# Halved inputs, folded squares, and inverse roots applied late in a one-layer streaming encoder

## The chip, the cores and the metric

One Trainium2 chip, all 8 cores. Each core runs the same program on its own 128 of the 1024 prompt tokens and its own one of 8 decode streams (16 tokens); there is no exchange between cores. The time is in device microseconds, that of the slowest core. Engines in the profile: PE is TensorE (PEld its weight loads), DVE VectorE, ACT ScalarE, POOL GpSimd, SP the engine that issues the transfers.

## What is computed

The reference, cut to what matters here (depth 1, model width 1024, 16 heads of 64 in 4 key/value groups, feed-forward 2816):

```python
def mixer_inputs(x, norm_w, w_in, q_norm_w, k_norm_w):
    xn = rms_norm(x, norm_w)
    h, gb, gc, q, k, v, g_conv, g_attn = jnp.split(xn @ w_in, SPLITS, axis=-1)
    q = rms_norm(q.reshape(b, t, N_KV_HEADS, GROUP, HEAD_DIM), q_norm_w)
    k = rms_norm(k.reshape(b, t, N_KV_HEADS, HEAD_DIM), k_norm_w)
    ...
# causal 3-tap convolution of gc*h, times gb; windowed attention of q over k, v with a sink per head:
#   s = q.k * HEAD_DIM**-0.5; p = softmax([s, sink]) without the sink's column; o = p @ v
# x = x + (sigmoid(g_conv) * y_conv + sigmoid(g_attn) * y_attn) @ w_out
# x = x + (silu(xn2 @ w_gate) * (xn2 @ w_up)) @ w_down,  xn2 = rms_norm(x)
```

A root-mean-square norm divides each token by the root of the mean of its squares, so its inverse root is one number per token; that of the query norm is one per token and head.

## The kernel before

A core holds 274 columns of x (128 of the halo, 16 decode, 2 of the convolution's prefix, 128 own; 146 of them, MC, are needed beyond the keys and values), with the features in 8 tiles of 128 on the partitions. The weights are streamed as 63 units of 1 MB through 5 buffers (`raw`), in a fixed order written out in the program of each engine: unit 0 the keys, units 1 to 4 the queries (two feature tiles each), unit 5 the values, from unit 6 (`U_MIX`) the mixer's h, C, B and gate, from 26 the output projection, from 30 the feed-forward, from 52 the down projection. SP issues a unit's load when the unit five before it has been used.

Units 0 to 5 are multiplied in float32 directly: `key_unit`, `whole_tile` and `v_unit`, two passes for each matmul. From unit 6 each weight is split in a high part (ScalarE, line 573, three units ahead) and a low part (VectorE, line 728, two units ahead), and TensorE does two matmuls for each tile (lines 368 and 370). Units alternate between two pairs of PSUM banks, and a unit waits until the unit two before it has been read (`bank_read`).

Each engine walks over the units n in the same order; `between(2*n + t)` puts work in after tile t of unit n: the sums of squares, the roots, and the six units of attention (`score`, `transposes`, `values`), each six half-units after the one before, the first after unit 6.

Before the change x and the key weights arrive in quarters. `xw` is x times the norm's weight; keys and queries are multiplied from `xw` and scaled afterwards by the inverse root of the token (`rms1`), while the values are multiplied from the normalised x. The squares of x are reduced over the 8 tiles by one VectorE reduction (line 739) and summed over the partitions by a matmul with ones (line 402). For each query pair VectorE scales the result (line 780, which frees the banks), ScalarE squares it (line 601), TensorE sums over the head two units later (line 414), ScalarE takes the root (line 660), VectorE the reciprocal (line 873) and two products (line 876). The code below has the line numbers of the profile.

## Time and profile before

| what | value |
|---|---|
| median of 3 runs | 319.71 us (312.07 to 322.13) |
| the profiled execution | 310.73 us |
| its span (slowest core, 2) | 309.0 us; the others 305.6 to 307.4 |
| TensorE busy | 288.0 us (93%) |
| VectorE / ScalarE / GpSimd busy | 226.7 / 171.4 / 77.4 us |
| HBM read | 67.49 MB, 221 GB/s over the span |

In a row of the timeline the first number is the start in us from the span's start, the second how long the row lasts (instructions of one kind that follow one another are merged, with their count behind the x); in brackets stands how long the engine stood idle before it, and what released it. In a list of waits the three numbers are the sum in us, the number of times and the longest. PEclk is the clock granted to TensorE as a share of its full rate.

### The profile page before, as it was taken

Reading aid. Unit: us, or ns where it says so; the run is one execution under the profiler, and the core shown is the slowest. Engines: PE = TensorE matmul, PEld = TensorE weight load, DVE = VectorE, ACT = ScalarE, POOL = GpSimd, SP = SyncE. Lnnn points to the kernel's source line nnn. Section 1 sums busy time; section 2 is a strip of 40 time slices with the busy share of each in tenths; the row PEclk is TensorE's granted clock in tenths of the full one; section 3 lists DMA queues with packets and bytes.
Section 4 is the critical chain, followed back from the end, with each engine's and each line's share of the span. In section 5 each row is a group of like instructions: output and inputs, shape, how many; then the busy total and the mean of one; then the engine's idle time right before and its main releaser. Section 6 shows DMA issues by size and latency. Waiting matters only on the chain. (4 is left out here: it accounts for less than half of the span.)

```text
span 309.0 us, 5530 instructions; the slowest of 8 cores (305.6 to 309.0 us)
## 1 busy us (share of the span) xinstructions
PE 288.0 (93%) x2274; PEld 273.8 (89%) x2274; DVE 226.7 (73%) x280; ACT 171.4 (55%) x257; POOL 77.4 (25%) x67
## 2 busy tenths in 40 slices
PE   0889978899999999999989989999999999899996
PEld 0669967698989898989879989999999999899995
DVE  0276099999897988896769765968787787697631
ACT  1203332765667386947658666757575757665500
POOL 1100000000000000003730036777778685300000
PEclk9988899899999999999998999999999999999999
DMA  6999761974757756566674738494959596789100
GB/s 132 263 319 311 264 256 41 347 219 164 243 216 248 235 199 215 194 212 222 249 274 140 269 136 290 188 333 176 338 189 332 206 325 216 274 258 348 30 12 19
DMA packets 12690, 68.75 MB, mean 223 GB/s; under 512 B 1892, under 2 KB 3704, under 8 KB 4728
## 3 DMA queue, kind: packets, MB, share of 16 engines
q1 hardware_dynamic: 12664, 68.39, 64.4%
q8 instruction: 18, 0.29, 0.4%
q14 instruction: 8, 0.07, 0.1%
HBM read 67.49 MB, written 0.90 MB: 221 GB/s over the span
## 5 line engine op out<-in xcount | busy, mean ns | idle before, releaser
L728 DVE TENSOR_TENSOR w_parts<-raw,w_parts 128x2048 fp32r<-128x2048 f32 x57 | 134.9, 2372 | 0.0
L573 ACT ACTIVATE w_parts<-raw 128x2048 fp32r<-128x2048 f32 x57 | 108.9, 1912 | 11.2 <-PE banks L370 6.5
L368 PE MATMUL banks<-x_parts,w_parts 128*128 128x288 f32 x352 | 87.5, 343 | 1.0 <-DVE whole L767 0.9
L368 PE MATMUL banks<-xn_parts,w_parts 128*128 128x292 f32 x320 | 82.0, 347 | 1.0 <-DVE q_raw L780 0.9
L370 PE MATMUL banks<-x_parts,w_parts 128*128 128x144 f32 x352 | 80.9, 230 | 0.0
L370 PE MATMUL banks<-xn_parts,w_parts 128*128 128x146 f32 x320 | 74.0, 231 | 0.0
L368 PEld LDWEIGHTS banks<-x_parts,w_parts 128*128 128x128 f32 x352 | 66.3, 188 | 1.5 <-issue 1.2
L370 PEld LDWEIGHTS banks<-x_parts,w_parts 128*128 128x128 f32 x352 | 67.5, 192 | 0.0
L368 PEld LDWEIGHTS banks<-xn_parts,w_parts 128*128 128x128 f32 x320 | 60.8, 190 | 4.2 <-issue 3.6
L370 PEld LDWEIGHTS banks<-xn_parts,w_parts 128*128 128x128 f32 x320 | 61.9, 193 | 0.1
L368 PE MATMUL banks<-hid_parts,w_parts 128*128 128x288 f32 x176 | 43.1, 340 | 1.2 <-DVE hid_parts L855 1.2
L306 POOL TENSOR_TENSOR gu<-whole,rms 128x288 f32<-128x288 f32 x22 | 37.6, 1710 | 23.7 <-DVE whole L767 23.3
L297 POOL TENSOR_TENSOR merged<-o,conv 128x32 f32<-128x32 f32 x4 | 8.9, 2232 | 131.2 <-DVE o L818 131.2
L370 PE MATMUL banks<-hid_parts,w_parts 128*128 128x144 f32 x176 | 40.3, 229 | 0.0
L368 PEld LDWEIGHTS banks<-hid_parts,w_parts 128*128 128x128 f32 x176 | 33.1, 188 | 1.3 <-DVE hid_parts L855 1.3
L370 PEld LDWEIGHTS banks<-hid_parts,w_parts 128*128 128x128 f32 x176 | 33.7, 191 | 0.0
L767 DVE TENSOR_TENSOR whole<-banks,part 128x288 f32<-128x288 f32 (+1 forms) x38 | 17.3, 454 | 22.1 <-ACT part L589 22.1
L312 POOL TENSOR_TENSOR hid<-silu,gu 128x144 f32<-128x144 f32 x22 | 25.8, 1172 | 21.5 <-ACT silu L642 10.2
L368 PE MATMUL banks<-merged_parts,w_parts 128*128 128x288 f32 x64 | 17.9, 366 | 2.3 <-DVE merged_parts L850 1.5
L360 PEld LDWEIGHTS banks<-xw,raw 128*128 128x128 f32 x128 | 18.8, 213 | 0.5
L360 PE MATMUL banks<-xw,raw 128*128 128x146 f32 x128 | 18.9, 312 | 0.0
L348 PE MATMUL banks<-xw,raw 128*128 128x274 f32 x32 | 10.2, 479 | 7.9 <-DMA raw<-in_w 7.9
(126 smaller groups left out, 275.8 us busy)
## 6 DMA issues: line engine op xcount, KB each, us to landing
raw<-in_w SPq DMA_DIRECT2D x62, 1024.0 KB, 6.4
x<-in_x SPq DMA_DIRECT2D x4, 274.0 KB, 7.8
raw<-in_w SPq DMA_DIRECT2D x4, 256.0 KB, 9.4
out_y<-y SPq DMA_DIRECT2D x8, 72.0 KB, 2.1
keys_s<-in_cache_k SPq DMA_DIRECT2D x1, 128.0 KB
cache_v<-in_cache_v SPq DMA_DIRECT2D x1, 128.0 KB
out_k_own<-keys SPq DMA_DIRECT2D x1, 128.0 KB, 7.2
out_v_own<-v SPq DMA_DIRECT2D x1, 128.0 KB, 5.2
```

Source lines behind the costliest of these rows:

```text
L297: gp.tensor_tensor(m[:, :, 0:DEC_T], o_p[:, :, 0:DEC_T], c[:, :, 0:DEC_T], ALU.add)
L306: gp.tensor_tensor(gu[:, f % 2], whole[:, f % 2, :, 0:TC], rms2[:, :].unsqueeze(1).broadcast_to([P, 2, TC]), ALU.mult).then_inc(gu_ready, 1)
L312: gp.tensor_tensor(hid[:, f % 4, :], silu[:, f % 2, :], gu[:, f % 2, 1, :], ALU.mult).then_inc(hid_ready, 1)
L348: mm = pe.matmul(pair(U_K)[:, t, 0:XC], block_of(U_K, 2 * k + t), xw[:, k, :], start=(k == 0), stop=(k == KT - 1))
L360: mm = pe.matmul(pair(n)[:, t, 0:MC], block_of(n, KT * t + k), xw[:, k, S0:], start=(k == 0), stop=(k == KT - 1))
L368: pe.matmul(out[:, 0:2 * width], block_of(n, i, 0), parts[:, k, :, :].rearrange("p e c -> p (e c)"), start=first, stop=last, skip_group_ch ...
L370: return pe.matmul(out[:, 0:width], block_of(n, i, 1), parts[:, k, 0, :], start=False, stop=last, skip_group_check=True)
L573: act.activation(w_parts[:, m % SLOTS, 0, :], raw[:, n % RAW, :], ACT.Copy).then_inc(w_hi, 1)
L728: dve.tensor_tensor(w_parts[:, m % SLOTS, 1, :], raw[:, n % RAW, :], w_parts[:, m % SLOTS, 0, :].bitcast(F32), ALU.subtract).then_inc(w_lo, 1)
L767: dve.tensor_tensor(out, pair(n)[:, :, 0:cols], part[:, n % 2, :, 0:cols], ALU.add).then_inc(bank_read, 1)
```

## The change

1. x and the weights of unit 0 come in two halves each instead of four quarters; `key_unit` waits once for each half.
2. The squares of x are added up by VectorE in steps (`fold`, 548 then 274 columns for each half, and a last add), instead of one reduction. A second add writes the decode tokens' sums eight times side by side (`x_rep`).
3. Behind the sum of squares TensorE does three one-column matmuls, which give the same sums with the tokens on the partitions; ScalarE and VectorE make per-token roots (`x_col`), inverse roots (`x_rcol`) and a bias (`q_bias`) of them.
4. The values are multiplied from `xw`, and the inverse root of the token is the scale of ScalarE's copy out of PSUM. The normalised x of the mixer is written by one product over 8 tiles instead of 8.
5. Queries are not normalised. ScalarE squares the PSUM result of each pair, VectorE multiplies it by the norm's weight (which frees the banks). The sums over the heads are made once, after the values, with the tokens on the partitions: 12 matmuls of one or two columns. GpSimd copies the decode columns of the squares and of the queries for them (`q_s_sq`, `q_s`). One root over 18 columns, one reciprocal (`q_rms`); it scales the negated maximum (one more VectorE operation for each attention unit) and is the per-partition scale of the exponentials.

```diff
-QUARTERS = KT // 2
+HALVES = 2
+HK = KT // HALVES
...
-        q, q_s = sb("q", [P, KT, P]), sb("q_s", [P, 2, GROUP, DEC_T])
+        q, q_s, q_s_sq = sb("q", [P, KT, MC]), sb("q_s", [P, 2, GROUP * DEC_T]), sb("q_s_sq", [P, 2, GROUP * DEC_T])
+        x_col, q_bias, q_rms = sb("x_col", [P, 3]), sb("q_bias", [P, 3]), sb("q_rms", [P, NH + 2])
+        q_root, x_rcol = sb("q_root", [P, NH + 2]), sb("x_rcol", [P, 3])
+        x_half, x_rep = sb("x_half", [P, XC]), sb("x_rep", [P, P])
...
-            for h in range(QUARTERS):
-                ks, cols = slice(2 * h, 2 * h + 2), slice(h * UW // QUARTERS, (h + 1) * UW // QUARTERS)
+            for h in range(HALVES):
+                ks, cols = slice(HK * h, HK * (h + 1)), slice(h * UW // HALVES, (h + 1) * UW // HALVES)
                 sp.dma_start(x[:, ks, :], io["x"][:, ks, :]).then_inc(x_in[h], 16)
...
             gp.tensor_copy(x_own[:, :, DEC_T:], x[:, :, S0 + OWN0:]).then_inc(x_own_ready, 1)
+
+            gp.wait_ge(heads_sq, 1 + PAIRS)
+            gp.tensor_copy(q_s_sq[:, :, :].rearrange("p a (t c) -> p (a t) c", c=DEC_T), q_sq[:, :, 0:DEC_T]).then_inc(q_s_ready, 1)
+            gp.wait_ge(bank_read, BANK_READS[U_V - 1])
+            gp.tensor_copy(q_s[:, :, :].rearrange("p a (t c) -> p (a t) c", c=DEC_T), q[:, :, 0:DEC_T]).then_inc(q_s_ready, 1)
...
-                            pe.wait_ge(xn_ready, k + 1)
-                        mm = pe.matmul(banks[0:rows, V_BANKS[g], 0:NV], x[:, k, c0:c0 + rows],
+                        mm = pe.matmul(banks[0:rows, V_BANKS[g], 0:NV], xw[:, k, c0:c0 + rows],
                                        raw[:, U_V % RAW, k * NV:(k + 1) * NV], start=(k == 0), stop=(k == KT - 1))
                 for k in range(KT):
                     for j in range(NKV):
                         rows, cols = slice(32 * j, 32 * j + DEC_T), slice(k * NV + HD * j, k * NV + HD * (j + 1))
-                        mm = pe.matmul(banks[rows, V_BANKS[2], 0:HD], x[:, k, S0:S0 + DEC_T], raw[:, U_V % RAW, cols],
+                        mm = pe.matmul(banks[rows, V_BANKS[2], 0:HD], xw[:, k, S0:S0 + DEC_T], raw[:, U_V % RAW, cols],
...
-                    if k % 2 == 0:
-                        pe.wait_ge(first_in[k // 2], 16)
+                    if k % HK == 0:
+                        pe.wait_ge(first_in[k // HK], 16)
...
+                pe.wait_ge(x_ss_step, 5)
                 pe.matmul(banks[:, 7, 0:XC], ones[:, :], x_ss[:, :], start=True, stop=True).then_inc(ss1_done, 1)
+                for g, tokens in enumerate((x_ss[:, 0:HALO], x_ss[:, S0 + OWN0:XC], x_rep[:, :])):
+                    mm = pe.matmul(banks[:, 6, g:g + 1], tokens, ones[:, 0:1], start=True, stop=True)
+                mm.then_inc(ss1_done, 1)
...
-            def query_sums(n):
-                i = n - U_Q
-                pe.wait_ge(heads_sq, i + 2)
-                pe.wait_ge(root1_done if i < 2 else heads_root, 1 if i < 2 else i)
-                mm = pe.matmul(banks[:, 6 + i % 2, 0:2 * MC], blockones[:, :],
-                               q_sq[:, i % 2].rearrange("p t c -> p (t c)"), start=True, stop=True)
+            def query_sums():
+
+                pe.wait_ge(heads_sq, 1 + PAIRS)
+                pe.wait_ge(q_s_ready, 2)
+                for t in range(KT):
+                    at = 4 * (t // 2) + t % 2
+                    pe.matmul(banks[:, 6, at:at + 3:2], q_sq[:, t, OWN0:MC], blockones[:, 0:HD + 1:HD], start=True, stop=True)
+                for z in range(2):
+                    for s in range(2):
+                        mm = pe.matmul(banks[HD * s:HD * (s + 1), 6, NH + z:NH + z + 1], q_s_sq[:, z],
+                                       blockones[:, HD * s:HD * s + 1], start=True, stop=True)
                 mm.then_inc(heads_sum, 1)
...
-                    pe.wait_ge(q_ready, 4 * a + 2 * jj + 2)
+                    pe.wait_ge(bank_read, BANK_READS[U_Q + 2 * a + jj])
...
-                if t == 0 and U_Q + 2 <= n <= U_V + 1:
-                    query_sums(n - 2)
+                if half == 2 * U_V + 1:
+                    query_sums()
...
+            act.wait_ge(ss1_done, 2)
+            act.activation(x_col[:, :], banks[:, 6, 0:3], ACT.Sqrt, bias=eps[:, :], scale=1.0 / D).then_inc(root1_done, 1)
...
-                    if kind == "k":
-                        act.activation(k_sq[:, :, :], k_raw[:, :, :], ACT.Square).then_inc(heads_sq, 1)
-                    else:
-                        if i >= 2:
-                            act.wait_ge(heads_sum, i)
-                        act.activation(q_sq[:, i % 2], q_raw[:, i % 2], ACT.Square).then_inc(heads_sq, 1)
+                    act.activation(k_sq[:, :, :], k_raw[:, :, :], ACT.Square).then_inc(heads_sq, 1)
+                elif kind == "q":
+                    act.wait_ge(unit_done, n + 1)
+                    act.activation(q_sq[:, 2 * i:2 * i + 2, :], pair(n)[:, :, 0:MC], ACT.Square).then_inc(heads_sq, 1)
                 elif kind == "v":
                     act.wait_ge(unit_done, n + 1)
-                    act.activation(v[:, 0, :], banks[:, 4, 0:NV], ACT.Copy).then_inc(v_copied, 1)
-                    act.activation(v[:, 1, :], banks[:, 5, 0:NV], ACT.Copy).then_inc(v_copied, 1)
+                    act.wait_ge(col_done, 1)
+                    act.activation(v[:, 0, :], banks[:, 4, 0:NV], ACT.Copy, scale=x_rcol[:, 0:1]).then_inc(v_copied, 1)
+                    act.activation(v[:, 1, :], banks[:, 5, 0:NV], ACT.Copy, scale=x_rcol[:, 1:2]).then_inc(v_copied, 1)
...
-                if t == 0 and U_Q + 2 <= n <= U_V + 1:
-                    i = n - 2 - U_Q
-
-                    act.wait_ge(heads_sum, i + 2)
-                    if i >= 2:
-                        act.wait_ge(q_ready, 2 * (i - 1))
-                    act.activation(q_root[:, i % 2].rearrange("p t c -> p (t c)"), banks[:, 6 + i % 2, 0:2 * MC], ACT.Sqrt,
-                                   bias=eps64[:, :], scale=1.0).then_inc(heads_root, 1)
-                    if i == PAIRS - 1:
-                        act.activation(spare[:, 3:4], eps[:, :], ACT.Exp)
+                if half == 2 * U_V + 1:
+
+                    act.wait_ge(heads_sum, 2)
+                    act.wait_ge(col_done, 2)
+                    act.activation(q_root[:, 0:NH], banks[:, 6, 0:NH], ACT.Sqrt, bias=q_bias[:, 1:2])
+                    act.activation(q_root[:, NH:], banks[:, 6, NH:NH + 2], ACT.Sqrt, bias=q_bias[:, 2:3]).then_inc(heads_root, 1)
+                    act.activation(spare[:, 3:4], eps[:, :], ACT.Exp)
...
+                                               scale=q_rms[:, 8 * a + 4 * jj + h:8 * a + 4 * jj + h + 1],
...
+                    act.wait_ge(xn_ready, 1)
+                    act.activation(xn_parts[:, :, 0, :], x_sq[:, :, 0:MC], ACT.Copy).then_inc(xn_hi, 1)
...
-            dve.tensor_reduce(x_ss[:, :], x_sq[:, :, :].rearrange("p k c -> p c k"), AX_X, ALU.add).then_inc(x_ss_done, 1)
+            def weigh(h):
+
+                dve.wait_ge(x_in[h], 16)
+                for k in range(HK * h, HK * (h + 1)):
+                    dve.tensor_scalar(xw[:, k, :], x[:, k, :], small_col("norm_mix", k), None, ALU.mult).then_inc(xw_ready, 1)
+
+            def fold(h):
+
+                k = HK * h
+                dve.wait_ge(x_sq_done, h + 1)
+                dve.tensor_tensor(x_sq[:, k:k + 2, :], x_sq[:, k:k + 2, :], x_sq[:, k + 2:k + 4, :], ALU.add).then_inc(x_ss_step, 1)
+                dve.wait_ge(x_ss_step, 2 * h + 1)
+                out = x_sq[:, k, :] if h else x_half[:, :]
+                dve.tensor_tensor(out, x_sq[:, k, :], x_sq[:, k + 1, :], ALU.add).then_inc(x_ss_step, 1)
+
+            weigh(0)
+            fold(0)
+            weigh(1)
+            fold(1)
+            dve.wait_ge(x_ss_step, 4)
+            dve.tensor_tensor(x_rep[:, :].rearrange("p (r c) -> p r c", c=DEC_T),
+                              x_half[:, S0:S0 + DEC_T].unsqueeze(1).broadcast_to([P, P // DEC_T, DEC_T]),
+                              x_sq[:, HK, S0:S0 + DEC_T].unsqueeze(1).broadcast_to([P, P // DEC_T, DEC_T]), ALU.add)
+            dve.tensor_tensor(x_ss[:, :], x_half[:, :], x_sq[:, HK, :], ALU.add).then_inc(x_ss_step, 1)
             dve.wait_ge(root1_done, 1)
             dve.reciprocal(rms1[:, :], root1[:, :]).then_inc(rms1_done, 1)
+            dve.wait_ge(root1_done, 2)
+            dve.reciprocal(x_rcol[:, :], x_col[:, :]).then_inc(col_done, 1)
+            dve.scalar_tensor_tensor(out=q_bias[:, :], in0=x_col[:, :], scalar=HD * EPS, in1=x_col[:, :], op0=ALU.mult,
+                                     op1=ALU.mult).then_inc(col_done, 1)
             dve.wait_ge(rms1_done, 1)
 
             def normalize():
-                dve.wait_ge(x_own_ready, 1)
                 dve.wait_ge(xw_ready, KT)
-                for k in range(KT):
-                    dve.tensor_tensor(x[:, k, :], xw[:, k, :], rms1[:, :], ALU.mult).then_inc(xn_ready, 1)
+                dve.wait_ge(x_ss_step, 5)
+                dve.tensor_tensor(x_sq[:, :, 0:MC], xw[:, :, S0:], rms1[:, S0:].unsqueeze(1).broadcast_to([P, KT, MC]), ALU.mult)\
+                    .then_inc(xn_ready, 1)
...
-                    if n - U_Q >= 2:
-                        dve.wait_ge(q_ready, 2 * (n - U_Q - 1))
-                    dve.tensor_tensor(q_raw[:, (n - U_Q) % 2], pair(n)[:, :, 0:MC],
-                                      rms1[:, S0:].unsqueeze(1).broadcast_to([P, 2, MC]), ALU.mult).then_inc(bank_read, 1)
+                    i = n - U_Q
+                    dve.wait_ge(heads_sq, i + 2)
+                    dve.tensor_scalar(q[:, 2 * i:2 * i + 2, :], pair(n)[:, :, 0:MC], small_col("qn"), None, ALU.mult)\
+                        .then_inc(bank_read, 1)
...
-                if t == 0 and U_Q + 2 <= n <= U_V + 1:
-                    i = n - 2 - U_Q
-                    a, j = divmod(2 * i, GROUP)
-                    dve.wait_ge(heads_root, i + 2)
-                    dve.reciprocal(q_root[:, i % 2], q_root[:, i % 2]).then_inc(heads_rms, 1)
-                    dve.wait_ge(heads_rms, i + 2 if i else 1)
-                    for out, c in ((q[:, 2 * i:2 * i + 2, :], slice(OWN0, MC)), (q_s[:, a, j:j + 2, :], slice(0, DEC_T))):
-                        dve.scalar_tensor_tensor(out=out, in0=q_raw[:, i % 2, :, c], scalar=small_col("qn"),
-                                                 in1=q_root[:, i % 2, :, c], op0=ALU.mult, op1=ALU.mult).then_inc(q_ready, 1)
+                if half == 2 * U_V + 1:
+                    dve.wait_ge(heads_root, 2)
+                    dve.reciprocal(q_rms[:, :], q_root[:, :]).then_inc(heads_rms, 1)
+                    dve.wait_ge(heads_rms, 2)
...
+                        dve.tensor_tensor(level[0], level[0], rms, ALU.mult).then_inc(soft_step, 1)
+                        dve.wait_ge(soft_step, 5 * z + 2)
```

## Rows read from the trace of the kernel before

**Rows 1.** What TensorE waited for, core 2: total us, times, longest us.

```profile
PE banks L348 <- DMA raw<-in_w: 7.9, 2, 7.0
...
PE banks L332 <- DVE q_raw L780: 1.8, 1, 1.8
...
PE banks L402 <- DVE x_ss L739: 1.4, 1, 1.4
```

**Rows 2.** Timeline of core 2, 11 to 24 us: start, us, engine, line, operation.

```profile
11.89 6.17 PE L348 MATMUL banks<-xw,raw 128*128 128x274 f32 x24 [0.83 <-DMA raw<-in_w]
...
15.49 3.84 DVE L739 TENSOR_REDUCE x_ss<-x_sq 128x274 f32<-128x2192 f32 x1 [0.54 <-ACT x_sq L580]
15.78 1.77 PEld L348 LDWEIGHTS banks<-xw,raw 128*128 128x128 f32 x8 [0.36 <-DMA raw<-in_w]
...
19.48 0.82 PE L402 MATMUL banks<-x_ss,ones 128*128 128x274 f32 x2 [1.42 <-DVE x_ss L739]
...
20.12 7.36 PE L360 MATMUL banks<-xw,raw 128*128 128x146 f32 x48
...
23.40 2.92 DVE L748 TENSOR_TENSOR x<-xw,rms 128x274 f32<-128x274 f32 x8
```

**Rows 3.** Timeline of core 2, 36 to 43 us.

```profile
36.67 1.91 ACT L573 ACTIVATE w_parts<-raw 128x2048 fp32r<-128x2048 f32 x1 [4.69 <-DMA raw<-in_w]
...
38.49 0.49 ACT L660 ACTIVATE q_root<-banks,eps 128x292 f32<-128x292 f32 x1
...
39.01 1.98 DVE L873 RECIPROCAL q_root<-q_root 128x292 f32<-128x292 f32 x1 [7.50 <-ACT q_root L660]
...
41.77 0.46 DVE L780 TENSOR_TENSOR q_raw<-banks,rms 128x292 f32<-128x292 f32 x1
...
42.49 7.14 PE L332 MATMUL banks<-raw,x 128*128 128x256 f32 x32 [1.80 <-DVE q_raw L780]
```

**Rows 4.** Timeline of core 2, 46 to 60 us.

```profile
46.71 2.29 DVE L728 TENSOR_TENSOR w_parts<-raw,w_parts 128x2048 fp32r<-128x2048 f32 x1
...
50.58 0.76 PE L414 MATMUL banks<-q_sq,blockones 128*128 128x292 f32 x2
...
52.28 0.37 PE L368 MATMUL banks<-xn_parts,w_parts 128*128 128x292 f32 x1 [0.94 <-DVE q_raw L780]
...
54.28 0.70 PE L414 MATMUL banks<-q_sq,blockones 128*128 128x292 f32 x2
...
58.08 0.59 PE L431 MATMUL banks<-mask,chunk 2*128 2x512 bf16 x2 [1.16 <-issue]
...
59.93 0.61 PE L368 MATMUL banks<-xn_parts,w_parts 128*128 128x292 f32 x1
```

**Rows 5.** Timeline of core 2, VectorE and GpSimd from 142 us.

```profile
142.42 2.28 DVE L728 TENSOR_TENSOR w_parts<-raw,w_parts 128x2048 fp32r<-128x2048 f32 x1
142.59 2.23 POOL L297 TENSOR_TENSOR merged<-o,conv 128x32 f32<-128x32 f32 x1 [126.75 <-DVE o L818]
```

**Rows 6.** Groups of instructions by line and shape, core 2: busy us, mean ns.

```profile
L642 ACT ACTIVATE silu<-gu 128x144 f32<-128x144 f32 x22 | 7.0, 320 | 10.3 <-POOL gu L306 10.3
L460 PE MATMUL banks<-ident,probs 128*128 128x128 f32 x32 | 4.2, 274 | 0.0
L439 PE MATMUL banks<-keys,q 64*64 64x192 f32 x64 | 4.0, 375 | 0.0
L622 ACT ACTIVATE x_parts<-x,small 128x144 fp32r<-128x144 f32 x8 | 2.9, 406 | 2.3 <-DVE x L827 2.3
...
L901 DVE TENSOR_TENSOR soft<-soft,small 128x4 f32<-128x4 f32 x4 | 0.7, 164 | 0.1
```

**Rows 7.** What TensorE waited for, core 5.

```profile
PE banks L460 <- DVE probs L911: 1.0, 1, 1.0
```

**Rows 8.** Two stretches of core 2: busy time of each engine, PEclk, DMA share.

```profile
20.00:42.50 22.50, 20.70 (x139) 19.95 (x137) 10.99 (x18) 6.37 (x9) 0.00 (x0) 0.87 0.85 285
58.00:62.50 4.50, 4.42 (x30) 3.43 (x31) 4.46 (x4) 2.24 (x4) 0.00 (x0) 0.62 1.08 368
```

More of the change, by code:

```diff
@@ L283, in _ @@
                 half = slice(HD * s, HD * (s + 1))
-                gp.wait_ge(consts, 6 + s)
+                gp.wait_ge(consts, 5 + s)
                 gp.memset(blockones[half, half], 1.0).then_inc(consts, 1)
-            gp.wait_ge(consts, 8)
+            gp.wait_ge(consts, 7)
             gp.memset(o[:, :, DEC_T:OWN0], 0.0).then_inc(consts, 1)
-            for h in range(QUARTERS):
+            for h in range(HALVES):
                 gp.wait_ge(x_in[h], 16)
@@ L445, in score @@
                         mm = pe.matmul(banks[half, 4 + s, 0:P + DEC_T],
-                                       q_s[half, a].rearrange("p j c -> p (j c)"), keys_s[half, a, :], start=True, stop=True)
+                                       q_s[half, a], keys_s[half, a, :], start=True, stop=True)
                 mm.then_inc(scores_done, 1)
@@ L452, in transposes @@
                 if z == 0:
-                    pe.wait_ge(heads_root, 1 + PAIRS)
+                    pe.wait_ge(heads_root, 2)
                 else:
```

66 lines of the change are left out of this document (29 added, 37 removed).

## Prediction

> **What bounds the kernel now.** I read the waits of TensorE first, because TensorE is busy for 93% of the span and everything that shortens the time must shorten its queue. The list [rows 1] is short: of some 21 us in which TensorE stands, 7.9 are the first weights, and four waits belong to the stage that the change touches: 1.8 us before the value projection (line 332), 1.4 us before the sum of squares of x (line 402), and, written behind their rows, 0.94 us before the first mixer unit and 1.16 us in front of the first scores [rows 4]. After the first mixer unit TensorE hardly stands at all, so what this stage gives back at its end (start of unit 7, the second mixer unit, 59.93 us [rows 4]) reaches the end of the kernel, and nothing else in the change can.
>
> Then I followed the stage in time, on core 2, the slowest. The head [rows 2]: the last quarter of the key weights lands at 15.78 us, the key matmuls end at 18.06 (11.89 + 6.17), but VectorE's reduction runs from 15.49 for 3.84 us, so the sum of squares starts at 19.48 and the first query unit at 20.12. The middle [rows 3]: ScalarE is waiting for the DMA of unit 6 (its split into a high part comes next in program order) and gets it at 36.67; only then comes the root of query pair 0 (38.49), VectorE's reciprocal (39.01, 1.98 us), two multiplications, and at 41.77 the read of query unit 2, which frees the PSUM pair that the value unit needs: it starts at 42.49, though TensorE was free at 40.69. The end [rows 4]: VectorE is still paying the reciprocals and is late for the read of query unit 3 (unit 6 starts at 52.28) and for the mask (scores at 58.08). So VectorE, behind a late DMA, bounds this stretch; from unit 7 on it is TensorE.
>
> **The change part by part.** The profiled execution took 310.73 us, 1.7 above its span of 309.0; the median of the runs shown is 319.71 (312.07 to 322.13). I sum against 310.73. About 2% is what a measurement of this kernel can tell from no change.
>
> *Inputs in halves.* Eight transfers become four, the bytes stay. TensorE can start the key unit only with half the input, and after the last half has landed 16 of the 32 passes remain instead of 8: at 6.17/24 = 0.26 us a pass [rows 2] that is 4.1 us. If the last half lands when the last quarter did, 15.78, the key unit ends at 19.9 instead of 18.06. No row shows a half-sized transfer here. It may land some 2 us earlier (half as many transfers, packets twice as long) or, at worst, a little later; I take 1 us earlier, 14.8, and a key unit that ends at 18.9, with ends of 17.8 and 20.5.
>
> *Squares folded by adds.* The 3.84 us reduction goes; three short adds and the replicated one come. The row for a 274-column operation on two tensors gives 2.92/8 = 0.37 us [rows 2], so the fold of the second half, 548 and 274 columns, and the last two cost some 1.8 us; one half's squares and products come before. From the second half of x they end before the key matmuls do, so that the 1.4 us wait goes. In its place: the key unit's longer tail, and three one-column matmuls behind the sums, six passes, which I price by a transpose's pass, 4.2/32 = 0.13 [rows 6]: 0.8 us. First query unit at 18.9 + 0.6 + 0.8 = 20.3 against 20.12: nothing won, nothing lost, ends -1.1 and +1.8.
>
> *Query pairs without roots.* Removed from VectorE before the value unit: the reciprocal and two multiplications. The order in ScalarE's queue is unchanged, so the square of query unit 2 still stands behind the split of unit 6, which waits for its DMA: 36.67, then 38.49, and a square of the price of the root (0.49), so VectorE reads query unit 2 at 39.01, where the reciprocal started, not at 41.77 [rows 3]. TensorE itself loses two sums over queries before this point, which took 0.76 us where one stands by itself [rows 4] and less in the stream, so I take half a microsecond each: free at 39.7 instead of 40.69. Value unit at 42.49 - 2.76 = 39.73: 2.8 us won. If the removed sums save nothing on TensorE, 1.8. This hangs on the DMA, which is busy for 0.85 of the stretch from 20 to 42.5 us [rows 8], so that unit 6 lands by the bytes ahead of it and not by TensorE's pace; larger packets may move it by up to 1 us.
>
> *One sum over all queries, after the values.* This is the added wait, on TensorE, and everything of the mixer is queued behind it. It waits for two copies on GpSimd, the second behind VectorE's read of query unit 3. VectorE reads unit 2 at 39.01, then does the key reciprocal and three key products: from 41.77 to 46.71 that took 4.94 [rows 3, 4], so it begins the low part of unit 6 at 43.95, reads query unit 3 at 46.2, one low part (2.28) later, and goes at about 46.5 straight into the low part of unit 7. The copy starts in the same moment. In the one place of the trace where GpSimd starts an operation just behind such a low part [rows 5], a 32-column add took 2.23 us and ended at 144.82, 0.12 after VectorE's 144.70. So I let the copy end at 46.5 + 2.28 + 0.1 = 48.9. The value unit takes 50.58 - 42.49 = 8.09 and ends at 47.8: TensorE waits 1.1 us. The Trainium skill has the reason, in its page SBUF — State Buffer, section Who interferes with whom: VectorE with two inputs in SBUF and a GpSimd operation that reads SBUF share a port that the first holds for its whole instruction, while the other blocks. The trace agrees with its 2.23 us; if the copy went through unhindered the wait would be nil and the forecast 1.1 us lower. The sums are 12 matmuls of two passes: 16 passes on 128 columns of weights at 0.13 and 8 on 64 at 4.0/64 = 0.06 [rows 6], 2.6 us; all at the one or the other price, 1.5 to 3.1. I keep 2.6, since the weights are the transposes' shape. They end at 51.5, and unit 6 starts there instead of 52.28.
>
> *Unit 6 and the scores.* Two removed query sums stood at 50.58 and inside unit 6 (54.28). Unit 6 took 58.08 - 1.16 - 52.28 = 4.64; without them two tiles of 54.28 - 52.28 = 2.0 each, 4.0 [rows 4]. It ends at 55.5. The mask, which came 1.16 us late, is now cast right behind VectorE's low part of unit 7 (48.8), and ScalarE copies the values while the sums run, so the scores follow at once: 55.5 against 58.08. The scores' 1.85 us stay; unit 7 starts at 57.35 instead of 59.93. VectorE's one product over 8 tiles instead of 8 small ones, and ScalarE's scales on the value copies, lie beside query and value matmuls and cost nothing there; if that cover were gone, a few tenths.
>
> *Attention.* Each of six units gets one more VectorE operation, 0.16 us [rows 6], and a pointer scale in the exponentials. A copy with a pointer scale took 0.41 us where an activation without took 0.32 for 144 columns [rows 6]: 0 to 0.09 for each of four or two exponentials, so 0.2 to 0.6 us a unit on the way from scores to transposes. Cover: VectorE now arrives at the first scores without the last query pair's 2.8 us of work that delayed them, so I take 0; uncovered it is 2 to 3 us.
>
> Sum: 59.93 - 57.35 = 2.6 us. 310.73 - 2.6 = 308.1.
>
> **The rivals.** *More comes back* (303 to 306.5). On core 5 the first transposes wait 1.0 us for the late chain [rows 7]; with an earlier chain this goes. And from 58 to 62.5 us core 2 had a granted clock of 0.62 [rows 8], which stretched the scores and the start of unit 7 by about 1.5 us; that stretch followed the wait before the scores, and may not return. Together with a head 1.1 us shorter: 308.1 - 3.6 = 304.5. Against it: other cores have their stretch at the lower of the two levels elsewhere, so it may only move.
>
> *The attention chain turns slower* (311 to 314). If VectorE, which is nearly always busy between the units' low parts, does not get the work back, the 0.2 to 0.6 us a unit appear as waits of the transposes: on core 5 they already wait [rows 7]. Price up to 3.0 us: 308.1 + 3.0 = 311.1. It turns the change into a loss from 2.6/6 = 0.43 us a unit, and where such a wait is followed by another stretch at the lower clock, as the one before the scores was (some 1.5 us, twice), to 314. Against: in most units TensorE had no wait there.
>
> *The gain stays in the wait* (309.5 to 311). The copy on GpSimd comes later, or the sums cost 3.1, or the key unit ends at 20.5 and pushes query unit 3: each takes 0.5 to 1.8 of the 2.6. The trace would then show TensorE standing for more than 1.1 us before the sums over queries, or a value unit later than 39.73.
>
> **How the numbers follow.** The forecast (306.5 to 309.5) has 0.55, more coming back 0.20, the gain staying in the wait 0.14, the attention chain 0.11. The likeliest time is 308.1. For 8 in 10 the range takes the larger gain down to 303.5 and the slower cases up to 313.5. Faster by over 2% (under 304.5) 0.13, only at the end of the first rival; within 2% 0.83; slower by over 2% (above 317) 0.04, which would need the attention chain to cost more than its bound.
>
> **What would show it.** Right: the value unit starts 2 to 3 us earlier, right behind VectorE's read of query unit 2, itself right behind ScalarE's split of unit 6; no wait before the sum of squares; a new wait of about 1 us before the sums over queries, released by GpSimd, whose copy ends with VectorE's low part of unit 7; the sums about 2.6 us; no wait before the first scores; unit 7 at about 57.4; the rest of the span unchanged. Wrong: if the DMA of unit 6 lands at another time, if the last half lands more than 1 us off 14.8, or if transposes start to wait for the probabilities.

## The result, and the profile after

The changed kernel took 307.46 us (median of 4 executions, 307.24 to 307.82), the kernel before beside it 315.89 us (median of 4, 311.29 to 322.13): ratio 0.9866, 95% interval 0.9838 to 0.9894, inside the 2% that count as no change. The profiled execution took 307.62 us with spans of 302.4 to 305.8 us. The forecast was 308.1. Some executions ran disturbed on one half of the chip, the profiled ones of e3 and e4 among them; they are in the medians, but in no ratio and no count of this document.

The sum came out; two of its terms did not. Nearly everything is decided between the first input and the start of unit 7, so the table gives the means over the 8 cores of a few starts in that stretch, each read from the cores' timelines of the profiled execution (us). The lower lines are kernels of the experiments. Query clock is the mean granted clock from the first query unit to the value unit; the last column counts cores that show a granted clock of 0.5 (1.2 GHz) between the end of the values and the scores.

| kernel (chip) | unit 6 landed | value unit | unit 6 | unit 7 | span, mean / slowest | query clock | cores at 0.5 |
|---|---|---|---|---|---|---|---|
| before, first call | 34.7 | 40.6 | 50.4 | 57.5 | 306.7 / 309.0 | 0.90 | 0 |
| changed, first call | 32.9 | 36.7 | 48.1 | 55.6 | 304.2 / 305.8 | 1.00 | 8 |
| changed (2) | 32.2 | 38.6 | 50.2 | 57.1 | 305.8 / 309.1 | 0.89 | 6 |
| before with halves (2) | 32.4 | 39.4 | 48.5 | 55.4 | 304.5 / 306.8 | 0.89 | 0 |
| changed, sums spread (2) | 32.4 | 39.8 | 48.8 | 54.4 | 303.2 / 304.9 | 0.91 | 0 |
| before (11) | 35.0 | 40.8 | 50.7 | 57.9 | 307.3 / 308.3 | 0.91 | 0 |
| changed (11) | 32.1 | 38.5 | 50.2 | 56.9 | 305.5 / 309.5 | 0.88 | 4 |
| halves and fold (11) | 32.5 | 39.2 | 48.8 | 55.9 | 304.5 / 306.2 | 0.89 | 0 |
| the same with short passes (11) | 32.2 | 39.3 | 51.1 | 58.4 | 305.0 / 307.6 | 0.88 | 4 |

In the first call the value unit gained 3.9 us, of which 2.0 were given back before unit 7.

The head, changed kernel, core 7, timeline from 9 us (the lines that answer to [rows 2]):

```profile
10.97 9.15 PE L354 MATMUL banks<-xw,raw 128*128 128x274 f32 x32 [10.97 <-DMA raw<-in_w]
13.75 1.12 ACT L593 ACTIVATE x_sq<-x 128x1096 f32<-128x1096 f32 x1 [8.14 <-DMA x<-in_x]
...
15.66 0.72 DVE L758 TENSOR_TENSOR x_sq<-x_sq 128x548 f32<-128x548 f32 x1
16.41 0.45 DVE L761 TENSOR_TENSOR x_sq<-x_sq 128x274 f32<-128x274 f32 x1
16.89 0.29 DVE L768 TENSOR_TENSOR x_rep<-x_half,x_sq 128x128 f32<-128x128 f32 x1
17.10 0.43 DVE L771 TENSOR_TENSOR x_ss<-x_half,x_sq 128x274 f32<-128x274 f32 x1
...
19.96 0.62 PE L408 MATMUL banks<-x_ss,ones 128*128 128x274 f32 x2
...
20.42 0.50 PE L410 MATMUL banks<-ones,x_ss 128*128 128x1 f32 x4
```

The key matmuls are one run of 32 passes without a stop, and `x_ss` is there at 17.53, 2.4 us before TensorE can take it: the wait of 1.4 us is gone. The first query unit starts at 19.6 on the mean of the cores, as before.

The halves also show on SyncE (SPq), which issues the transfers in order. Core 2, the issue of units 1 and 2, the kernel before and then the changed one:

```profile
8.38 1.33 SPq L252 DMA_DIRECT2D raw<-in_w  x2
```

```profile
3.12 1.31 SPq L256 DMA_DIRECT2D raw<-in_w  x2
```

With four issues fewer ahead of it, unit 1 goes out at 3.1 to 3.2 us on every core (5.2 to 8.9 before) and lands at 16.7 on the mean (17.9 before). So the stream of weights is ahead from its first unit on. Whether the earlier issue or the larger transfers do it, no run here separates.

The middle, core 2 (answers to [rows 3]), timeline from 32 us:

```profile
32.89 1.91 ACT L587 ACTIVATE w_parts<-raw 128x2048 fp32r<-128x2048 f32 x1 [4.36 <-DMA raw<-in_w]
34.71 0.39 ACT L614 ACTIVATE q_sq<-banks 128x292 f32<-128x292 f32 x1
35.13 0.52 DVE L815 TENSOR_SCALAR q<-banks,small 128x292 f32<-128x292 f32 x1 [6.05 <-ACT q_sq L614]
...
35.87 1.47 PE L338 MATMUL banks<-raw,xw 128*128 128x256 f32 x6
```

Split, square, read, value unit: the chain is the forecast one. It starts 3.8 us earlier, with the landing of unit 6 (32.89 against 36.67). TensorE comes free at the same moment: its query units end at 36.03 by the same timeline, and it shows no wait before the values on this core.

The end, core 2 (answers to [rows 4]), GpSimd's row and then TensorE's of the timeline from 42 us:

```profile
42.91 2.29 POOL L300 COPY q_s<-q 128x128 f32<-128x128 f32 x1 [4.75 <-DVE q L815]
```

```profile
45.35 2.84 PE L425 MATMUL banks<-blockones,q_sq 128*128 128x2 f32 x16 [1.38 <-POOL q_s L300]
48.12 0.59 PE L428 MATMUL banks<-blockones,q_s_sq 128*64 128x1 f32 x8
48.64 0.61 PE L374 MATMUL banks<-xn_parts,w_parts 128*128 128x292 f32 x1
49.05 0.33 PE L376 MATMUL banks<-xn_parts,w_parts 128*128 128x146 f32 x1
49.17 0.54 PE L374 MATMUL banks<-xn_parts,w_parts 128*128 128x292 f32 x1
```

Here is the new wait, 1.38 us, released by GpSimd. And here is what nobody had forecast: the matmuls of unit 6 take 0.54 and 0.33 us. At the end of the unit, at full clock again, they take less:

```profile
53.40 0.34 PE L374 MATMUL banks<-xn_parts,w_parts 128*128 128x292 f32 x1
...
53.57 0.23 PE L376 MATMUL banks<-xn_parts,w_parts 128*128 128x146 f32 x1
```

Windows of core 7, which had no such wait (query units, values, sums, unit 6; the columns are the busy time of PE, PEld, DVE, ACT and POOL, then PEclk, DMA share, GB/s; they answer to [rows 8]):

```profile
21.01:37.90 16.89, 16.89 (x134) 16.72 (x134) 9.24 (x10) 7.67 (x10) 0.00 (x0) 1.00 0.82 261
37.91:45.90 7.99, 7.99 (x98) 6.80 (x96) 7.52 (x9) 2.43 (x3) 2.58 (x2) 1.00 0.67 232
45.93:48.10 2.17, 2.17 (x30) 2.15 (x24) 0.00 (x0) 1.94 (x6) 0.00 (x0) 1.00 0.00 0
48.13:55.30 7.17, 7.17 (x36) 7.13 (x32) 2.56 (x2) 3.72 (x5) 0.00 (x0) 0.52 0.95 286
```

TensorE is busy throughout and has its full 2.4 GHz until the sums are done; unit 6 then runs at a granted clock of 0.52 and takes 7.2 us, where the same matmuls at full clock take 4.0 (below). All eight cores show such a stretch at the lower level, for 3.4 or for 6.8 us: on cores 0, 2 and 4 it begins during the sums, on the others at their end or up to 1.2 us behind it.

What TensorE waited for, core 2 (answers to [rows 1]), then the exponentials on core 4, in the changed kernel and in the kernel before on the third chip (groups by shape from 55 us; busy us, mean ns):

```profile
PE banks L354 <- DMA raw<-in_w: 8.9, 1, 8.9
...
PE banks L425 <- POOL q_s L300: 1.4, 1, 1.4
...
PE banks L491 <- ACT probsT L699: 0.9, 1, 0.9
```

```profile
L684 ACT ACTIVATE probs<-banks,soft,q_rms 128x256 f32<-128x256 f32 x16 | 8.8, 562 | 12.8 <-DVE soft L935 12.8
```

```profile
L672 ACT ACTIVATE probs<-banks,soft 128x256 f32<-128x256 f32 x16 | 7.4, 473 | 13.8 <-DVE soft L901 13.8
```

The pointer scale costs 0.09 us an exponential. On TensorE the wait before one group of the attention's products (line 491) grew from 0.2 us to 0.9; that the scale is its cause was not tested. The wait of 1.0 us before the transposes [rows 7] fell to 0.2 or to nothing.

### The profile page after: what moved, and what is told of

It is laid out like the page before. It is cut to its first block and busy times, and to the rows that moved or that the text cites. A ratio compares the mean times of both kernels' runs of the same rounds, so it can differ in the third digit from the quotient of the medians.

```text
span 305.8 us, 5553 instructions; the slowest of 8 cores (302.4 to 305.8 us)
## 1 busy us (share of the span) xinstructions
PE 286.0 (94%) x2296; PEld 274.4 (90%) x2296; DVE 216.6 (71%) x275; ACT 173.1 (57%) x256; POOL 79.8 (26%) x68
## 5 line engine op out<-in xcount | busy, mean ns | idle before, releaser
L374 PE MATMUL banks<-xn_parts,w_parts 128*128 128x292 f32 x320 | 84.1, 352 | 0.0
L376 PE MATMUL banks<-xn_parts,w_parts 128*128 128x146 f32 x320 | 75.3, 235 | 0.0
L374 PEld LDWEIGHTS banks<-xn_parts,w_parts 128*128 128x128 f32 x320 | 62.4, 195 | 2.5 <-issue 1.6
L376 PEld LDWEIGHTS banks<-xn_parts,w_parts 128*128 128x128 f32 x320 | 63.4, 198 | 0.0
L320 POOL TENSOR_TENSOR hid<-silu,gu 128x144 f32<-128x144 f32 x22 | 25.7, 1170 | 21.5 <-ACT silu L657 10.2
L604 ACT ACTIVATE part<-banks 128x288 f32<-128x288 f32 (+1 forms) x42 | 16.9, 403 | 5.9 <-PE banks L376 5.9
L374 PE MATMUL banks<-merged_parts,w_parts 128*128 128x288 f32 x64 | 17.8, 366 | 2.3 <-DVE merged_parts L885 1.5
L354 PE MATMUL banks<-xw,raw 128*128 128x274 f32 x32 | 9.1, 451 | 11.0 <-DMA raw<-in_w 11.0
L354 PEld LDWEIGHTS banks<-xw,raw 128*128 128x128 f32 x32 | 7.0, 222 | 12.7 <-DMA raw<-in_w 11.0
```

The source lines that it names most:

```text
L320: gp.tensor_tensor(hid[:, f % 4, :], silu[:, f % 2, :], gu[:, f % 2, 1, :], ALU.mult).then_inc(hid_ready, 1)
L354: mm = pe.matmul(pair(U_K)[:, t, 0:XC], block_of(U_K, 2 * k + t), xw[:, k, :], start=(k == 0), stop=(k == KT - 1))
L374: pe.matmul(out[:, 0:2 * width], block_of(n, i, 0), parts[:, k, :, :].rearrange("p e c -> p (e c)"), start=first, stop=last, skip_group_ch ...
L376: return pe.matmul(out[:, 0:width], block_of(n, i, 1), parts[:, k, 0, :], start=False, stop=last, skip_group_check=True)
L604: act.activation(part[:, n % 2, :, 0:cols], pair(n)[:, :, cols:2 * cols], ACT.Copy).then_inc(part_ready, 1)
```

## The experiments

**The wait for GpSimd, and the place of the sums.** The first four ran together on a chip where the kernel before took 312.33 us. The first question was whether the new wait (0.5 to 1.4 us; the expectation of e1 names four cores, the trace has it on six, all but 5 and 7) is what came back, or the sums themselves, or the head.

In e1 VectorE writes the decode columns itself when it reads a query unit, so nothing waits for GpSimd's copy:

```diff
-            gp.tensor_copy(q_s[:, :, :].rearrange(...), q[:, :, 0:DEC_T]).then_inc(q_s_ready, 1)
...
+                    dve.tensor_scalar(q_s[:, a, ...], pair(n)[:, :, 0:DEC_T], small_col("qn"), None, ALU.mult)
```

> Edit: GpSimd no longer copies the decode columns of the queries; VectorE writes them from PSUM in a small operation of its own ahead of each query read. Theory (the added wait is GpSimd's copy held up behind VectorE's low part of unit 7): the wait of 0.5 to 1.4 us before the sums over queries goes on cores 0, 2, 3 and 4, the first mixer unit starts up to 1.4 us earlier there, and the time falls by about 1 us to some 306.5. If the stretch at the lower clock that follows comes from that wait, it shortens from 6.8 us on the cores that waited to 3.4 or nothing and the time falls to 305; if it comes from the short matmuls of the sums, it stays on every core. Rival (the wait only stands in for something else that is late, such as VectorE's read of query unit 3): the wait stays under another releaser and the time stays at 307.5.

In e2 the sums move from behind the values into the middle of unit 6 (`half == 2 * U_MIX` on TensorE, ScalarE and VectorE); e3 does both.

> Edit: the sums over queries, with their roots and the reciprocal, move from behind the value unit to between the two tiles of the first mixer unit. Theory: the copy of GpSimd is then long done, so the wait goes on all cores; the sums stand between long matmuls, and if the lower clock needs the run of small matmuls and waits that now precedes it, the stretch at 0.5 goes too: 1.4 us from the wait and 1.7 to 3.4 from the clock, time 304 to 305.5. Rival (the sums alone bring the lower clock, wherever they stand): only the wait goes, 306 to 306.5. Second rival (the root and the reciprocal now come too late for the first scores): TensorE waits at the first transposes and the time is 307 to 308.

> Edit: both edits together, sums between the tiles of the first mixer unit and the decode columns written by VectorE. Theory: the copy is already out of the way in the moved place, so nothing is added: within 0.3 us of the run with the moved sums alone. Rival (GpSimd's copy still decides in the moved place): 0.5 to 1 us under it.

In e4 the changed kernel has its inputs in quarters again.

> Edit: the inputs come in quarters again; all the rest of the change stays. The prediction's account (halves are worth nothing, the gain is VectorE's shorter chain): the value unit starts 2 to 3 us earlier than in the kernel before, the time is 307 to 308. Rival (the halves bring the gain: unit 6 lands earlier and the query units keep the full clock): unit 6 lands at 33.4 to 36.7 us as before, mean 34.7 instead of 32.9, the granted clock of the query units falls to 0.81 again on several cores, and the time is 309 to 310.

Measured against before: e1 314.37 us, 1.0059 (1.0007 to 1.0110); e2 315.28, 1.0004 (0.9937 to 1.0072); e3 314.35, 1.0091 (1.0061 to 1.0120); e4 312.92, 0.9959 (0.9876 to 1.0041). None gained; no kernel of this call can be set beside the changed one, which did not run in it. With quarters unit 6 landed at 35.1 on the mean (e4), with halves at 32.0 to 32.6 (e1 and e2). But e4, which is the change without its halves, is no slower than these, and on cores 4 to 7 its value unit starts at 38.1 on the mean, that of e1 at 39.0: inside the changed kernel no gain of the halves is shown. The traces of e1 and e2 carry more. In e1 no core waits for the sums, and yet (core 0, timeline, and the window of unit 6):

```profile
47.48 1.95 PE L423 MATMUL banks<-blockones,q_sq 128*128 128x2 f32 x16
49.36 0.40 PE L426 MATMUL banks<-blockones,q_s_sq 128*64 128x1 f32 x8
49.69 0.40 PE L372 MATMUL banks<-xn_parts,w_parts 128*128 128x292 f32 x1
```

```profile
49.69:55.30 5.61, 5.61 (x36) 5.57 (x32) 2.56 (x2) 3.72 (x5) 0.00 (x0) 0.70 1.01 334
```

Seven of eight cores still have the stretch at 0.5. In e2 five of eight have it, and there it moves with the sums and lasts up to 10.2 us: core 4's tiles ahead of the sums, the sums, and unit 6 behind them have clocks of 1.00, 1.00 and 0.67.

```profile
48.25:50.20 1.95, 1.95 (x22) 1.95 (x16) 0.00 (x0) 1.77 (x6) 0.00 (x0) 1.00 0.00 0
50.29:52.40 2.11, 2.11 (x26) 2.09 (x24) 0.00 (x0) 1.99 (x2) 0.00 (x0) 1.00 0.75 280
52.50:55.40 2.90, 2.90 (x17) 2.75 (x16) 0.27 (x1) 1.92 (x4) 0.00 (x0) 0.67 1.02 257
```

So the wait is not the cause. The new theory: the lower clock follows the sums themselves, 24 short passes in a row.

**Halves alone, the fold, and the sums spread.** The next four ran together on another chip, the changed kernel first, as control.

> The changed kernel once more, as the control of the runs beside it on the same chip. If the gain does not hang on the chip: ratio to the kernel before 0.984 to 0.99, as in the first comparison. If half of it came from query units at full granted clock, and this chip grants 0.81 there in both kernels: 0.99 to 1.0, with the value unit's start still 2 to 4 us earlier than in the kernel before.

It took 310.92 us against 310.18: 1.0005 (0.9972 to 1.0039), so here the change gained nothing, although its value unit starts 2.0 to 2.2 us ahead of that of either profile of before. In its trace the sums follow the values at once on all eight cores; without any wait for GpSimd, six cores have the slow stretch. e5 is the kernel before with the halves alone (the slices and waits that follow from it are left out here):

```diff
-QUARTERS = KT // 2
+QUARTERS = 2
...
```

> The kernel before with one edit of the change alone: x and the first weights come in halves; reduction, divisions, factors and roots stay as they were. Theory A (the first stage's gain is the removed x_ss wait and the factors' rows, the halves only join the key unit to one run): key matmuls start 2 us later and run without the stop for the third quarter, they end 0 to 0.5 us later than before, unit 6 lands within 1 us of the kernel before, time within 0.5% of it. Rival B (the halves free the queues, unit 6 lands earlier and the gain comes from there): unit 6 lands 1.5 to 2 us earlier (mean 32.9 against 34.7), the value unit starts about as much earlier, ratio 0.993 to 0.996.

307.07 us, 0.9910 (0.9884 to 0.9936): the halves alone give more here than the whole change. Unit 6 lands at 32.4, as rival B has it, and the ratio is even below its 0.993. The two intervals do not touch, so the rest of the change costs some 1% on this chip. By the table the control is 1.6 us behind e5 when unit 6 starts (50.2 against 48.5), though its values end no later (47.8 against 47.9): the block of sums itself lies between. From there to unit 7 both take 6.9 us.

e6 goes back to the single reduction in the changed kernel:

```diff
-            fold(0)
...
+            dve.tensor_reduce(x_ss[:, :], x_sq[:, :, :].rearrange("p k c -> p c k"), AX_X, ALU.add).then_inc(x_ss_step, 4)
```

> The changed kernel with the sum of squares of x made by the one VectorE reduction of before (3.8 us) in place of the two folds and the last adds; x_rep is then a copy of x_ss's columns. Theory A (with halves the squares are done early enough that the reduction lies under the key matmuls, too): x_ss ends at about 19 on the cores with late halves, x sums wait 0 to 0.6 us, time 0 to 0.3 us longer, no difference that can be measured. Rival B (the fold is what took the 1.4 us wait away): the wait of x sums comes back with 0.8 to 1.4 us, and the time rises by as much, 0.3 to 0.5%.

310.95 us, 1.0008 (0.9981 to 1.0036), the control's ratio: theory A. The reduction takes its 3.85 us and lies under the key matmuls (core 5, VectorE and TensorE, timeline from 8 us):

```profile
14.58 3.85 DVE L757 TENSOR_REDUCE x_ss<-x_sq 128x274 f32<-128x2192 f32 x1
```

```profile
9.45 9.81 PE L354 MATMUL banks<-xw,raw 128*128 128x274 f32 x32 [9.45 <-DMA raw<-in_w]
19.08 0.74 PE L408 MATMUL banks<-x_ss,ones 128*128 128x274 f32 x2
```

It is done at 18.43, TensorE comes at 19.08. The halves took the wait away, not the fold.

e8 is e1 with the sums of one head pair each behind four half-units:

```diff
-                if half == 2 * U_V + 1:
-                    query_sums()
+                at = {6: 0, 8: 1, 9: 2, 2 * U_V + 1: 3}.get(half)
+                if at is not None:
+                    query_sums(at)
```

> The changed kernel with the query sums spread: six short passes of a head pair each behind the sixth, eighth, ninth and last half unit from there, with the decode sums of two pairs behind the second and the fourth; VectorE writes the decode columns itself. 6 of 24 short passes are left behind the values. Theory A (the half-clock stretch of 3.4 to 6.8 us at about 46 to 50 us follows the long run of short matmuls): it is gone or shorter on most cores, the scores stage gets back 1.5 to 3.4 us, ratio to the changed kernel 0.989 to 0.995. Rival B (the stretch is due at that time whatever is issued there): it stays with its 3.4 us or more on most cores and the ratio is 0.997 to 1.003.

(Behind the values there remain 4 passes of two columns and 4 of one, not the 6 of the expectation.) 307.97 us, 0.9925 (0.9897 to 0.9954): theory A, 0.8% under the control with intervals that do not touch. No core has a stretch at 0.5 in unit 6. Of the 2.6 us by which unit 7 starts earlier than in the control (means of the table), 1.3 lie between unit 6 and unit 7, where the stretch stood; the other half lies ahead of unit 6 and was not taken apart. Windows of the last sums and of unit 6 on core 7:

```profile
48.65:49.30 0.65, 0.65 (x14) 0.63 (x8) 0.00 (x0) 0.52 (x2) 0.00 (x0) 1.00 0.00 0
49.39:53.40 4.01, 4.01 (x36) 4.00 (x32) 2.12 (x2) 3.92 (x10) 0.00 (x0) 1.00 0.49 186
```

In the control, the same windows of a core that escaped (4) and of the slowest one (3):

```profile
50.29:54.30 4.01, 4.01 (x36) 4.00 (x32) 2.56 (x2) 3.72 (x5) 0.00 (x0) 1.00 0.95 296
```

```profile
51.87:58.60 6.73, 6.73 (x34) 6.69 (x32) 2.56 (x2) 3.72 (x5) 0.00 (x0) 0.56 1.04 295
```

Unit 6 is 4.0 us of work and 6.7 on the slowest core. What that does to the kernel is in the list of spans and clocks by core, control, cores 3, 4 and 7:

```profile
core 3: 309.1 us, clock 0.966
core 4: 303.7 us, clock 0.991
...
core 7: 304.1 us, clock 0.991
```

Core 3 has 6.8 us at 0.5 and sets the time; 4 and 7 have none and end 5 us earlier. Against core 4, 2.7 of the 5.4 us arise between unit 6 and unit 7; core 3 also shows a granted clock of 0.81 for 29 us, core 4 for 15. Halves alone and the spread sums cannot be told apart, and both beat the kernel before and, on this chip, the changed one.

**The counter-test.** The last four ran on a third chip. The first is the kernel before itself.

> The kernel before itself, for its trace beside the others of this chip. Theory A (the halves alone gave 0.991 because unit 6 lands earlier and the key unit runs on without a stop): unit 6 lands at 34 to 35.5, 1.5 to 2.5 us later than in every kernel with halves, and V starts later by 1 us or more, at like granted clock. Rival B (the halves gained by the clock alone): unit 6 lands within 1 us of them and the query units show a lower granted clock here than in the kernel with halves.

Unit 6 landed at 35.0, 2.5 us later than with halves and fold on this chip, at 0.91 of the clock against 0.89: theory A. On core 0, ScalarE's split and the value unit, the kernel before, then halves and fold:

```profile
34.84 1.91 ACT L573 ACTIVATE w_parts<-raw 128x2048 fp32r<-128x2048 f32 x1 [4.92 <-DMA raw<-in_w]
...
40.66 0.67 PE L332 MATMUL banks<-raw,x 128*128 128x256 f32 x2 [1.76 <-DVE q_raw L780]
```

```profile
31.98 1.91 ACT L574 ACTIVATE w_parts<-raw 128x2048 fp32r<-128x2048 f32 x1 [2.24 <-DMA raw<-in_w]
...
38.12 3.18 PE L333 MATMUL banks<-raw,x 128*128 128x256 f32 x14
```

On this core the wait of 1.8 us before the values is gone with the queries still normalised. e9 is e5 with the change's 24 short passes and nothing else of it:

```diff
+            def short_passes():
+                pe.wait_ge(heads_root, 3)
+                for t in range(KT):
+                    at = 400 + 4 * (t // 2) + t % 2
+                    pe.matmul(banks[:, 7, at:at + 3:2], xw[:, t, XC - P:XC], blockones[:, 0:HD + 1:HD], start=True, stop=True)
+                ...
...
+                if half == 2 * U_V + 1:
+                    short_passes()
```

> The kernel before with inputs in halves (the one that measured 0.991 of before), and behind its values the same 24 short passes that the change issues there, on columns that nobody reads. Nothing else of the change. Theory A (half the clock follows a long run of short passes, whatever waits and whatever is normalised): a half-clock stretch of 3.4 to 6.8 us shows at 47 to 53 us on most cores, where the kernel with halves alone had none on any core in unit 6; the time rises by the passes (2.3 us, less 0 to 0.9 us of a wait that they cover) and 1 to 2.5 us of stretch: ratio to before 0.999 to 1.006. Rival B (the stretch comes from something else of the change): no stretch at 47 to 53 on most cores, ratio 0.995 to 0.999.

309.17 us against 310.27: 0.9961 (0.9940 to 0.9981). The time lies in rival B's range and below theory A's; its interval overlaps that of e10 below. So the cost of the passes is not shown by time. The trace is between the two: four of eight cores have the stretch (core 6, timeline):

```profile
50.31 2.18 PE L423 MATMUL banks<-blockones,xw 128*128 128x2 f32 x16
52.42 0.56 PE L426 MATMUL banks<-blockones,xw 128*64 128x1 f32 x8
52.91 0.61 PE L369 MATMUL banks<-xn_parts,w_parts 128*128 128x292 f32 x1
53.32 0.33 PE L371 MATMUL banks<-xn_parts,w_parts 128*128 128x146 f32 x1
53.44 0.54 PE L369 MATMUL banks<-xn_parts,w_parts 128*128 128x292 f32 x1
```

So the passes alone can bring it, though not on every core. Unit 7 starts 2.4 us later than in e10, all of it there when unit 6 starts (51.1 against 48.8), and the mean span is 0.5 us longer; where the later stages make up the rest was not settled.

e10 is e5 with the folded squares, the change without its deferral:

> The kernel before with halves and the folded squares, but normalised values and queries: the change without its deferral. Theory A (the fold lies under the key matmuls and is worth little; the deferral with its late block of sums costs what the halves bring): ratio to before 0.988 to 0.992, as with halves alone, and 1.5 to 3 us under the changed kernel. Rival B (the deferral is neutral, the halves alone were lucky): ratio within 0.3% of the changed kernel's in the same call.

308.03 us, 0.9939 (0.9917 to 0.9960), 0.2% above theory A's span and with an interval that overlaps that of the halves alone, and 3.3 us under the changed kernel on this chip. The changed kernel beside it:

> The changed kernel again, beside the two above. Ratio to before 0.987 as first, or 1.000 as in the control: if the deferral's cost is the half-clock stretch behind the sums, the ratio follows how many cores have it and for how long: 3.4 us on some cores 0.988 to 0.994, 6.8 us on the slowest core 0.996 to 1.002.

311.33 us against 310.27, without an interval; no gain again, and close to what was expected for 6.8 us on the slowest core. Four cores have the stretch, two of them (3 and 5) 6.8 us of it, and core 5 is the slowest.

Over all profiles but those of e3 and e4, the stretch at 0.5 between the values and the scores stands on 35 of 48 cores of the six with the block of short passes behind the values, on 5 of 8 with the block in unit 6, and on none of 40 of the five without a block. Without a block the lower level comes, too, but later and on fewer cores: for 3.4 us, 0.5 to 2.1 us after the scores begin, on 10 of these 40 cores (core 2 of [rows 8] is one), and on none of the 48.

## Why the prediction was right, and where it was not

The time was right to 0.6 us and the range held it, but by luck in good part. The sum was worked out on core 2, and there unit 7 started at 56.06 instead of 57.35 and the span fell by 5.0 us (309.0 to 304.0), not by 2.6. The time fell by 3.1 us, because now core 7 is the slowest, whose span went from 306.2 to 305.8. What the forecast did not have worked both ways: unit 6 landed earlier and the query units had their full clock, which gained, and behind the sums the clock fell, which lost. In the two later calls of the same kernel, without the full clock, it gained nothing (1.0005, and 311.33 against 310.27).

*Inputs in halves* is the first step that failed: "nothing won, nothing lost", and unit 6 moved "by up to 1 us" through larger packets. The head's own balance held on the mean (first query unit at 19.6 before and after), but not on core 2: the last half landed there at 13.2 and not at 14.8, the query units started at 18.96 and not at 20.3. (By its own terms the short end of that sum is 17.8 + 1.4 - 20.12 = -0.9, not -1.1.) The landing of unit 6 was mis-sized: 1.8 us earlier in the first call (3.8 on core 2), 2.5 on the third chip. These two landings, of the last half and of unit 6, are signs of being wrong that the prediction had named. Halves alone are worth 0.9% of the time in the kernel before; the rest of the change without them (e4) was not told from nothing.

*Squares folded by adds*: the wait went, as forecast, but the reduction would have lost it too, as e6 shows.

*Query pairs without roots*: the chain of split, square and read is right to its order. Its 2.8 us came on top of the earlier landing on core 2 (3.8 + 2.8 = 6.6, measured 42.49 - 35.87 = 6.6). That needed the clock as well: TensorE spent 17.1 us on the query units (18.96 to 36.03), where it had spent 20.6 (20.12 to 40.69) with two sums of queries among them. On the third chip, where the query units had 0.88 to 0.89 of the clock in both kernels, TensorE itself bounds the value unit once unit 6 lands early, and the deferral adds 39.2 - 38.5 = 0.7 us to what the halves give. The full clock of the query units in the first call, 1.00 on every core, did not return in two further calls of the same kernel; so it is not put down to the change, and why it was granted stays open.

*One sum after the values*: wait 1.1 forecast, 1.38 on core 2, 0.5 to 1.4 on six cores and none on cores 5 and 7. GpSimd's copy took 2.29 us from the moment in which VectorE began its low part of 2.28 us (42.77 for the copy, 42.63 for the low part, core 7), as priced from [rows 5]. The Trainium skill has this in its page SBUF — State Buffer, section Who interferes with whom: a VectorE instruction with two inputs in SBUF contends with a GpSimd instruction that reads SBUF. The trace agrees with its 2.29 us. GpSimd's copy of the squares, of the same shape, took 0.29 us beside a reciprocal (core 2, line 298). The sums cost 2.35 us at full clock (2.6 forecast), 3.4 on core 2, where the clock had already fallen. But nothing hung on the wait: e1 is without it, the control has it on no core, and neither gains on the kernel before.

*Unit 6 and the scores* is the second step that failed: "unit 6 took 4.64; without them ... 4.0". The work is right: 4.0 us at full clock on the control's core 4 and in the spread kernel, and the scores follow without a wait. What it left out is the granted clock of 0.5 behind the sums, which makes 5.6 to 7.2 of it on the cores that it hits, so that the stage from unit 6 to unit 7, 5.85 in the forecast, took 7.5 us on the mean of the first call against 7.1 before. The first rival of the prediction had such a stretch in its hands, read from [rows 8], as a loss that may go. Behind the scores it did go, on all three cores that had it; it came ahead of them instead, on all eight and for up to twice as long.

*Attention*: right at nothing lost. From unit 7 to the end the mean span is 248.6 us, 249.2 before. The exponentials' 0.09 each was the upper bound; of the two waits one grew by 0.7 us, and the other fell by 0.8 us or more on the cores that had it.

Why the gain depends on the call fits the metric, though no run isolates it. The kernel's time is its slowest core. In 7 of the 9 executions of the changed kernel that were compared in the last two calls, that core's mean granted clock was 0.966 to 0.968; without the block of sums, in 21 executions of e5, e8 and e10, no core of any execution was below 0.970. Each of eight cores has none, 3.4 or 6.8 us at half the clock, besides its time at 0.81, and the worst sum sets the time. In the first call the stretch was paid for by the full clock ahead of it.

## What to carry to other kernels

Moving the sums of a norm out of the stream and doing them once, over tiny tiles, saves work on the other engines and still can lose: here the run of one- and two-column passes took 2.35 us of TensorE with nothing beside it, and was followed by half the clock for the large matmuls behind it. Put such passes a few at a time between large ones; together with VectorE's writing the decode columns, which had gained nothing by itself in e1, that brought the changed kernel from 1.0005 to 0.9925. And before crediting a compound change, run its smallest part alone: here inputs in halves gave 0.991.

## What had not been expected of the hardware

TensorE's granted clock fell from 1.0 to 0.5, 2.4 to 1.2 GHz, while the engine was busy without a gap: 2.17 of 2.17 us in the window of the sums on core 7, and 4.01 of 4.01 us behind them where it did not fall. What it had done before the fall was the run of short passes (on core 2 the fall came 0.8 us into it, behind a wait of 1.38 us); why some cores are spared it was not found.

A third value, 0.8125, stands for up to 18.8 us at a time in the query units of most cores, in every kernel but the changed one of the first call; 48 passes of a query unit took 7.36 us with it on core 2 before [rows 2] and 6.21 without it in the changed kernel. The two cores of a pair (0 and 1, 2 and 3, and so on) have it at nearly the same times, other pairs of the same die at other times or not at all. The Trainium skill states this ratio, 13/16, in TensorE: Matmul & The Clock Gate, section Part 1: The HAM clock gate (the "warmup" mystery), as a limit that takes the whole die; in these rows it takes pairs, and the rows decide.

Transfers in halves moved the landing of a weight six units later forward by 1.8 to 2.5 us, with the same bytes.
